# Top-2 mixture of experts: from one expert a block to four experts a pass in strips of 32 columns

## The diff under test

The experts are sorted by their number of rows. The one with the most goes wholly to a loop over late blocks; the other 31 form eight groups, seven of 4 and one of 3. A group gets 3 passes (the last two groups 2), 22 in all, fixed when the program is built. In a pass each of the four experts has a strip of 32 rows: its stationary operand is 32 columns wide and its result goes to 32 partitions of the PSUM bank. Rows beyond an expert's 96 (or 64) also go to late blocks, which are of 128 rows and of one expert, as the blocks before; there is at least one. Weights are loaded by matrix for a whole group, 8 MB, in two halves, into two buffers in turn. The plan is computed with experts on partitions, its steps being partly matmuls. x goes to DRAM and is read back in the last phase, where before GpSimd copied it within SBUF.

```diff
-MAX_BLOCKS = -(-N_TOKENS * TOP_K // P) + EXPERTS
-SLOT_BLOCKS = MAX_BLOCKS + 2
+STRIPS, STRIP_ROWS = 4, 32
+PASSES = (3, 3, 3, 3, 3, 3, 2, 2)
+EXPERTS_IN = (4, 4, 4, 4, 4, 4, 4, 3)
+STRIP_BLOCKS = sum(PASSES)
+LATE_BLOCKS = 32
+SLOT_BLOCKS = STRIP_BLOCKS + LATE_BLOCKS
+WEIGHT_COLS = KC * D_EXPERT
...
-class ExpertWeights:
+class ExpertStrips:
 
 
     def __init__(self, nc, ctx):
...
+        def sb(name, shape, dt=F32):
+            return ctx.enter_context(nc.sbuf_tensor(f"ex_{name}", shape, dt))
+
+        self.matrix = [sb("matrix0", [P, STRIPS, WEIGHT_COLS])]
+        self.token, self.goal = sb("token", [P, SLOT_BLOCKS], I32), sb("goal", [P, SLOT_BLOCKS], I32)
+        self.order = sb("order", [1, EXPERTS], I32)
+        self.weights_in = [[nc.alloc_semaphore(f"ex_weights_in{b}{h}") for h in range(2)] for b in range(2)]
+
+    def experts_of(self, sp, g):
+
+        return [sp.value_load(self.order[0:1, 1 + STRIPS * g + j:2 + STRIPS * g + j], min_val=0, max_val=EXPERTS - 1) for j in range(EXPERTS_IN[g])]
+
+    def load_half(self, sp, t, m, half, experts):
+
+        name = ("w_gate", "w_up", "w_down")[m % 3]
+        rows = FC if m % 3 == 2 else KC
+        at = slice(half * rows // 2, (half + 1) * rows // 2)
+        for j, e in enumerate(experts):
+            to = self.matrix[m % 2][:, j, :].rearrange("p (k n) -> p k n", k=rows)
+            sp.dma_start(to[:, at, :], t[name][bass.ds(e, 1), :, :].rearrange("e (p k) n -> p (e k) n", k=rows)[:, at, :]).then_inc(self.weights_in[m % 2][half], 16)
...
+                    sp.dma_start(t["x_mid"][at, :], x_mid[:, :]).then_inc(x_stored, 16)
...
-                sp.wait_ge(experts_known, 1)
-                load_expert(sp, t["expert"], t, 0)
+                sp.wait_ge(order_kept, 1)
+                first_group = t["expert"].experts_of(sp, 0)
+                for half in range(2):
+                    t["expert"].load_half(sp, t, 0, half, first_group)
+                sp.wait_ge(x_stored, 16 * TILES)
...
+                v_.scalar_tensor_tensor(key_row[:, :], rank_bank[:, 0:EXPERTS], float(EXPERTS), iota[:, 0:EXPERTS], ALU.mult, ALU.subtract)
+                plan(v_.scalar_tensor_tensor(key_col[:, :], count_col, float(EXPERTS), expert_col, ALU.mult, ALU.subtract))
+                plan(v_.tensor_scalar(above[:, :], key_row[:, :], key_col[:, 0:1], None, ALU.is_gt))
+                plan(v_.tensor_reduce(place[:, :], above[:, :], AX.X, ALU.add))
+                v_.tensor_scalar(order_hot[:, :], iota[0:EXPERTS, 0:EXPERTS], place[0:EXPERTS, 0:1], None, ALU.is_equal).then_inc(order_marked, 1)
+                v_.tensor_scalar(first[:, :], place[:, :], 1.0, None, ALU.is_lt)
+                plan(v_.tensor_scalar(group_steps[:, :], fours[:, :], place[:, 0:1], None, ALU.is_le))
...
-                count = block_count(sp)
-                with sp.Fori(1, count) as b:
-                    load_expert(sp, w, t, b, (gate_done, up_done, down_done))
+                for g in range(GROUPS_OF_STRIPS):
+                    of_group = w.experts_of(sp, g)
+                    for m in range(max(3 * g, 1), 3 * g + 3):
+                        for half in range(2):
+                            if m >= 2:
+                                before, last = m - 2, nth((m - 2) // 3, PASSES[(m - 2) // 3])
+                                if half == 0:
+                                    sp.wait_ge(half_used, before + 1)
+                                else:
+                                    sp.wait_ge((gate_done, up_done, down_done)[before % 3], last)
+                            w.load_half(sp, t, m, half, of_group)
+
+                count = late_count(sp)
+                with sp.Fori(0, count) as b:
+                    e = sp.value_load(t["block_expert"][0:1, bass.ds(b, 1)], min_val=0, max_val=EXPERTS - 1)
+                    wait_apart(sp, t, hidden_done, b + STRIPPED)
+                    sp.dma_start(whole(0, KC), t["w_gate"][bass.ds(e, 1), :, :].rearrange("e (p k) n -> p (e k) n", k=KC)).then_inc(late_gate_in, 16)
+                    sp.dma_start(whole(1, KC), t["w_up"][bass.ds(e, 1), :, :].rearrange("e (p k) n -> p (e k) n", k=KC)).then_inc(late_up_in, 16)
+                    wait_apart(sp, t, down_done, b + STRIPPED)
+                    sp.dma_start(whole(2, FC), t["w_down"][bass.ds(e, 1), :, :].rearrange("e (p k) n -> p (e k) n", k=FC)).then_inc(late_down_in, 16)
...
+                def gather(g, p):
+                    if g > 0:
+                        for u in range(2):
+                            gp.wait_ge(x_turned[u], nth(g - 1, p) + 1)
+                    gp.indirect_dma_start(out=x[p][:, :], out_offset=None, in_=t["h_ffn"],
+                                          in_offset=bass.IndirectOffsetOnAxis(ap=w.token[:, nth(g, p):nth(g, p) + 1], axis=0)).then_inc(gathered[p], 16)
+
+                def scatter(g, p):
+                    gp.wait_ge(y_lo, nth(g, p) + 1)
+                    gp.wait_ge(y_hi, nth(g, p) + 1)
+                    after(gp, stored, 16 * nth(g, p))
+                    gp.indirect_dma_start(out=t["expert_rows"], out_offset=bass.IndirectOffsetOnAxis(ap=w.goal[:, nth(g, p):nth(g, p) + 1], axis=0),
+                                          in_=y[p][:, :], in_offset=None).then_inc(stored, 16)
...
+                for p in range(PASSES[0]):
+                    gather(0, p)
+                for p in range(PASSES[1]):
+                    gather(1, p)
+                for g in range(GROUPS_OF_STRIPS):
+                    for p in range(PASSES[g]):
+                        scatter(g, p)
+                        if p < passes_of(g + 2):
+                            gather(g + 2, p)
...
+                def weights_loaded(m, half):
+                    loads = sum(EXPERTS_IN[n // 3] for n in range(m % 2, m + 1, 2))
+                    pe.wait_ge(w.weights_in[m % 2][half], 16 * loads)
+
+                def rise(m, g, p, banks, done):
+
                     for k in range(KC):
-                        last = mm(gate_bank[:, :], x_t[:, k, :], w_gate[:, k, :], start=(k == 0), stop=(k == KC - 1))
+                        if p == 0 and k % 4 == 0:
+                            weights_loaded(m, k // 4)
+                        for j in range(EXPERTS_IN[g]):
+                            last = mm(banks[p][strip(j), :], x_t[p][:, k, strip(j)], chunk(m, j, k, 0), start=(k == 0), stop=(k == KC - 1))
+                        if p == PASSES[g] - 1 and k == 3:
+                            last.then_inc(half_used, 1)
+                    last.then_inc(done, 1)
+
+                def gate(g, p):
+                    for u in range(2):
+                        pe.wait_ge(x_copied[u], nth(g, p) + 1)
+                    if g > 0:
+                        pe.wait_ge(y_lo, nth(g - 1, p) + 1)
+                    rise(3 * g, g, p, gate_bank, gate_done)
+
+                def up(g, p):
+                    if g > 0:
+                        pe.wait_ge(y_hi, nth(g - 1, p) + 1)
+                    rise(3 * g + 1, g, p, up_bank, up_done)
+
+                def down(g, p):
+                    m = 3 * g + 2
+                    pe.wait_ge(h_copied[p % 2], side(p % 2, g, p) + 1)
+                    for k in range(FC):
+                        if p == 0 and k % 2 == 0:
+                            weights_loaded(m, k // 2)
+                        for cols, bank in enumerate((gate_bank[p], up_bank[p])):
+                            for j in range(EXPERTS_IN[g]):
+                                last = mm(bank[strip(j), :], hidden_t[p][:, k, strip(j)], chunk(m, j, k, cols), start=(k == 0), stop=(k == FC - 1))
+                        if p == PASSES[g] - 1 and k == 1:
+                            last.then_inc(half_used, 1)
+                    last.then_inc(down_done, 1)
...
+                for g in range(GROUPS_OF_STRIPS):
+                    for p in range(PASSES[g]):
+                        gate(g, p)
+                    up(g, 0)
+                    up(g, 1)
+                    turn_hidden(g, 0)
+                    if PASSES[g] == 3:
+                        up(g, 2)
+                        turn_hidden(g, 1)
+                        down(g, 0)
+                        turn_hidden(g, 2)
+                        next_x(g, 0)
+                        down(g, 1)
+                        next_x(g, 1)
+                        down(g, 2)
+                        next_x(g, 2)
+                    else:
+                        next_x(g, 0)
+                        down(g, 0)
+                        turn_hidden(g, 1)
+                        next_x(g, 1)
+                        down(g, 1)
...
+                count = late_count(pe)
+                with pe.Fori(0, count) as b:
...
+                    pe.wait_ge(late_gate_in, 16 * b + 16)
+                    for k in range(KC):
+                        last = mm(gate_bank[0][:, :], x_t[0][:, k, :], whole(0, KC)[:, k, :], start=(k == 0), stop=(k == KC - 1))
                     last.then_inc(gate_done, 1)
```

(137 more changed lines are left out.)

357 lines of the change are left out of this document (192 added, 165 removed).

## What the kernel has to compute

```python
def hier_moe(x, ...):
    h = rmsnorm(x, norm_g)
    ...                                    # g_idx: top-1 of 4 groups; top_i: top-2 of its 8 experts
    expert = g_idx[:, None] * EXPERTS_PER_GROUP + top_i
    return routed_experts(h, expert, gates, w_gate, w_up, w_down)

def expert_block(xe, e):                   # xe: rows of h that chose e, 1024 wide
    return (jax.nn.silu(xe @ w_gate[e]) * (xe @ w_up[e])) @ w_down[e]
                                           # w_gate[e], w_up[e]: 1024 x 512, w_down[e]: 512 x 1024
# the results are scaled by the gates, summed by row, added to x; then the final RMSNorm
```

## The kernel as it stood

| | |
|---|---|
| time, median of 3 runs | 2118.93 us (2109.06 to 2121.78) |
| the profiled execution's own time | 2113.55 us |
| its span in the profile | 2111.7 us |
| granted TensorE clock, mean | 0.928 |
| TensorE busy (matmul) | 1754.2 us, 83% |
| VectorE, ScalarE, GpSimd busy | 597.1, 430.7, 292.4 us |
| DMA, mean over the span | 244 GB/s |

### Its profile

One profiled execution on the slowest core, in us unless ns is written; L12 is line 12 of the kernel. 1 busy time (PEld: TensorE's weight loads), 2 busy tenths in 40 slices (PEclk: granted clock), 3 DMA queues, 4 the chain that ended last, 5 costly groups with the idle time before them and its releaser, 6 DMA issues. The chain is left out here.

```text
span 2111.7 us, 24666 instructions
## 1 busy us (share of the span) xinstructions
PE 1754.2 (83%) x8708; PEld 932.3 (44%) x8708; DVE 597.1 (28%) x1717; ACT 430.7 (20%) x911; POOL 292.4 (14%) x508
## 2 busy tenths in 40 slices
PE   5799998699986788865669966999999999999960
PEld 2354444355443555542335543444444444444420
DVE  0222222556663133332225552111111111111116
ACT  1121111455553122211114320000000000000002
POOL 0011010000000676600000000111111111111110
PEclk9799999799999699986789977999999999999985
DMA  9699994522321899929942205888888888888847
GB/s 334 216 293 309 293 312 130 122 53 85 103 67 45 319 358 346 345 100 411 415 145 90 84 30 225 304 324 315 312 315 328 316 303 324 317 323 307 322 163 242
DMA packets 123405, 514.29 MB, mean 244 GB/s; under 512 B 23192, under 2 KB 63800, under 8 KB 104824
## 3 DMA queue, kind: packets, MB, share of 16 engines
q1 hardware_dynamic: 94552, 331.68, 44.6%
q0 software_dynamic: 26400, 176.97, 23.2%
q10 hardware_dynamic: 2384, 4.72, 0.6%
HBM read 464.20 MB, written 116.23 MB: 275 GB/s over the span
## 5 line engine op out<-in xcount | busy, mean ns | idle before, releaser
L400 PE MATMUL a_bank<-a_w_in,a_x_t 128*128 128x512 f32 (+1 forms) x576 | 233.1, 566 | 6.6 <-DVE a_x_t L332 5.9
L1875 PE MATMUL ex_down_bank<-ex_w_down,ex_hidden_t 128*128 128x512 f32 x512 | 227.4, 597 | 12.3 <-issue 11.9
L1852 PE MATMUL ex_gate_bank<-ex_w_gate,ex_x_t 128*128 128x512 f32 x512 | 228.1, 599 | 0.7 <-issue 0.7
L1857 PE MATMUL ex_up_bank<-ex_w_up,ex_x_t 128*128 128x512 f32 x512 | 224.9, 592 | 0.0
L825 POOL DMA_INDIRECT lat_turned_pages<-cache_blocks,lat_block_index x128 | 121.3, 947 | 423.1 <-DVE lat_row_index L987 384.4
L400 PEld LDWEIGHTS a_bank<-a_w_in,a_x_t 128*128 128x128 f32 x576 | 110.2, 193 | 124.3 <-issue 101.5
L1852 PEld LDWEIGHTS ex_gate_bank<-ex_w_gate,ex_x_t 128*128 128x128 f32 x512 | 98.3, 192 | 125.0 <-issue 123.9
L1857 PEld LDWEIGHTS ex_up_bank<-ex_w_up,ex_x_t 128*128 128x128 f32 x512 | 97.3, 190 | 122.5 <-issue 122.5
L1875 PEld LDWEIGHTS ex_down_bank<-ex_w_down,ex_hidden_t 128*128 128x128 f32 x512 | 94.7, 190 | 124.6 <-issue 124.6
L1916 DVE TENSOR_TENSOR ex_hidden<-ex_gated,ex_up_bank 128x512 f32<-128x512 f32 x32 | 22.0, 689 | 419.4 <-PE ex_up_bank L1857 419.4
L1490 PE MATMUL mix_bank<-mix_w_out,mix_o_t 128*128 128x512 f32 x288 | 127.5, 601 | 1.8 <-DVE mix_o_t L1642 1.0
(11 more groups left out here) (302 smaller groups left out, 1963.0 us busy)
## 6 DMA issues: line engine op xcount, KB each, us to landing
ex_w_gate<-w_gate SPq DMA_DIRECT2D x32, 2048.0 KB, 7.9
ex_w_up<-w_up SPq DMA_DIRECT2D x32, 2048.0 KB, 7.9
ex_w_down<-w_down SPq DMA_DIRECT2D x32, 2048.0 KB
sw_v_new<-state_sw_v POOLq DMA_DIRECT2D x32, 1020.0 KB, 14.9
sw_k_new<-state_sw_k POOLq DMA_DIRECT2D x32, 1020.0 KB, 17.5
win_k_t<-window_k_t SPq DMA_DIRECT2D x8, 2560.0 KB, 15.1
win_v<-window_v SPq DMA_DIRECT2D x8, 2560.0 KB
com_y<-expert_rows SPq DMA_DIRECT2D x16, 512.0 KB
```

Of the source, the lines that this page charges most:

```text
L400: last = mm(proj[n][:, 0:width], x_t[:, k, :], w_in[:, k, c0:c0 + width], start=(k == 0), stop=(k == KC - 1))
L1852: last = mm(gate_bank[:, :], x_t[:, k, :], w_gate[:, k, :], start=(k == 0), stop=(k == KC - 1))
L1857: last = mm(up_bank[:, :], x_t[:, k, :], w_up[:, k, :], start=(k == 0), stop=(k == KC - 1))
L1875: last = mm(down_bank[:, cols], hidden_t[:, k, :], w_down[:, k, cols], start=(k == 0), stop=(k == FC - 1))
```

## Measured

New time over old: 0.9155, so faster.

The kernel went from 2116.99 us to 1935.55 us (median of 4 runs, 1933.58 to 1937.88): a ratio of 0.9155, 95% interval 0.9131 to 0.9178. In the profiled executions the span, from the first instruction to the last, fell from 2111.7 to 1936.1 us; these two happened to take a little less and a little more than their medians, so their difference is 175.6 us where that of the medians is 181.4.

The account below looks back on a forecast made before the run. TensorE bounds the expert stage before; after, DMA bounds it or ties. Passes 560 us plus late loop 35 make 595 against 740, 145 saved; 12 given back: 2119 - 145 + 12 is 1986, predicted 1985 us, range 1935 to 2040.

Parts of the forecast that it names:

- The cost of a pass: Expert stage: strips of four experts overlap at 110 to 120 ns each, so a pass costs about a block, 24 us.
- The 22 passes: Expert stage: 218 MB at 367 to 414 GB/s take 527 to 594 us; with the trailing last passes, 560 us taken.
- The tie: Expert stage: DMA, at 527 to 594 us, becomes the bound or ties with TensorE, at 528 us for 22 passes.
- The late loop: After the passes: runs once or twice, barely overlapped, 25 to 30 us each, 35 us taken.
- The start: Plan ahead of the passes: smaller VectorE steps but more of them, worth nothing either way.
- the storing of x that was to hide: Mixing stage: storing x to DRAM there hides, so no time was charged for it.
- Reading x back: Closing stage: x is read again, 4.5 MB more for DMA, 12 us given back.
- The feared slower end: Expert stage: strips with different weights overlap only by half, 222 ns each; passes 980 us, kernel about 2400; slower: chance 0.07.

## Afterwards

### Why the prediction was right in direction and short by 48 us

**The main cause.** The kernel became 181 us faster (2117.0 to 1935.6 us) because TensorE, which bounds the expert stage, now makes 22 passes, each for four experts side by side (in the last group three), and one late block for one expert, where it made 32 blocks for one expert each. A pass costs 22.9 us and a block cost 23.1 us, so 746 us became 555. That TensorE was the bound before is shown by a run of the kernel before that loaded half the weights: 2113.5 against 2117.3 us, and the 32 blocks took 745.8 us in both. That it is the bound after, but for some 12 us, is shown by halving the weights of the kernel after: 1924.0 against 1935.6 us, the passes 502.7 against 514.6 us. That the strips of four experts really run side by side is shown by 112 ns for an instruction that lasts 595 ns and costs 439 ns at full width; that their order is what brings it about is shown by reordering them alone: 1946.9 us with 4 instructions in a row to one strip, 2428.4 with 8, 2859.0 with 16.

The forecast was 1985 us with a range from 1935 to 2040. The measured 1935.55 us lies at its very lower edge. That four experts a pass cost what one cost was right; that DMA would set the pace of the passes was not, and there most of the difference lies.

**The cost of a pass** was forecast at 24 us, from strip instructions in the window attention stage of the kernel before: those with 128 columns of moving operand took 32 ns each, those with 512 took 222 ns each, in a stage whose granted clock was 0.74 (960 to 1010 us). It measured 22.9 us in the groups of three passes. This step held. The Trainium skill, TensorEngine Tiling (Array Packing), section Performance Considerations, gives four-fold column tiling for a stationary operand 32 wide; the trace agrees, with 439 ns at full width against 112 ns a strip. The step gave no thought to the order of the strips. It held because the change emits them in an order that lets them overlap.

**The 22 passes** were forecast at 560 us, because DMA was to be the bound or tie: 218 MB at 367 to 414 GB/s. They took 514.6 us. This is the term that was mis-sized. 367 GB/s came from dividing 316 GB/s by its busy share of 0.86, and that share does not grow in step with the rate: the kernel before with half its weights showed 181 GB/s at 0.54, the kernel after 410 at 1.00 and with half its weights 231 at 0.63, and with half of its matmuls left out 424 GB/s at 1.01. At 424 GB/s the loads take 67.4 us for a group of three passes, just under TensorE's 68.7, so TensorE alone sets the pace there; in the groups of two passes it waits 9.4 us for weights. The tie itself was nearly right: with half the matmuls the passes took 491.4 us, with half the weights 502.7 us, with both whole 514.6 us. The Trainium skill, DMA: Bandwidth & Descriptors, section Measured, has 425 GB/s for 16 MB, issued from GpSimd; the 424 GB/s measured here, with loads of 1 MB side by side issued from SyncE, come close to it.

**The late loop**, for the expert with the most rows and for what the passes leave over, was forecast at one or two rounds, 35 us in all. It ran once, for 40.3 us. Of these TensorE waited 11.4 us for a gather that GpSimd issues only behind the last scatter of the passes. That this gather could go earlier was not tried.

**The start** was forecast at nothing either way. In the two profiles it cost 10.9 us, all of it between the first gather and the first gate matmul: three gathered and transposed tiles ahead of it instead of one, and 8.4 us from the first gather to the first transpose instead of 4.2. The prediction had thought of the steps of the plan and not of these. Whether the plan itself, and the storing of x that was to hide, came out even is not shown to better than a few microseconds: the first gather is issued at 1288.2 us in both kernels, but in five more profiles of kernels that are the same as the kernel after up to there it comes between 1280.0 and 1292.8 us.

**Reading x back** was forecast at 12 us and cost 4.4 (up to 5.9 in the profiles of five more kernels with this closing stage): there DMA went from 229 GB/s at a share of 0.69 to 282 at 0.81, so most of the added 4.5 MB found room between the other transfers.

**The feared slower end**, strips with different weights overlapping only by half and the kernel at about 2400 us, did not come. But an overlap of half is real for another order: with 8 instructions of a strip in a row the same matmuls overlap about by half, and the kernel takes 2428.4 us. That this is near 2400 is chance, since different weights were not its cause.

Summed: 514.6 for 560, 40.3 for 35, +10.9 for nothing, +4.4 for 12, and a stage before of 746 for 740, that is 176 us of span saved where 133 were forecast. The medians differ by 181 us, 48 more than forecast.

### What to carry to other kernels

Where one side of a matmul is only half full and TensorE is the bound, put several small problems beside each other in column strips, and let the loop over the strips be the innermost one: with 8 or 16 instructions in a row to one strip this kernel was slower than the one before. Ahead of it, work out the time of the transfers that stay, since it soon becomes the floor: here 67.4 us a group under 68.7 us of TensorE, so that leaving out half of the strip matmuls is worth only 26 us. Do not take the ceiling of the transfers from a rate divided by its busy share; take the highest rate that any stage of the same kernel shows: 414 GB/s in the window stage of the kernel before stood nearer to the 424 of the run with half the matmuls than 367 did.

### What the runs showed of the hardware

- Instructions of different column strips run side by side even if up to 4 of the same strip stand in a row, 112 to 113 ns each; with 8 in a row it is 234 ns, with 16 339 ns. In the run with 16 in a row the last 4 of a strip overlap with the first 4 of the next, at every border, and the borders are 5.18 us apart, 12 times 0.43 us. That a strip takes up to four waiting instructions before it holds up the rest fits these numbers; it is an inference from them.
- In the run with 8 in a row, the program of down has four instructions to one bank and then four to the other, but they start in pairs, one of each bank, every 0.43 us. So instructions of one strip start ahead of some of another strip that are earlier in the program. The Trainium skill, TensorE: Matmul & The Clock Gate, section The mechanism, has matmuls start and end strictly in program order; these starts differ from that, and the measurement decides.
- The busy share of the DMA engines is 1.00 at 410 GB/s, in the kernel after, where TensorE waits for no weights in the groups of three passes, and 1.01 at 424 GB/s, with half of its matmuls left out, where TensorE waits in every group. A share of 1.00 alone does not show that DMA bounds a stage.
